# First attention: the exponential of unit u issued ahead of the copy of unit u-3's turned tiles

### What is the reference?

```python
def softmax_with_sink(s, sink):
    m = jnp.maximum(jnp.max(s, axis=-1, keepdims=True), sink)
    p = jnp.exp(s - m)
    return p / (jnp.sum(p, axis=-1, keepdims=True) + jnp.exp(sink - m))

# window_gqa, for a block of 128 queries: the neighbouring blocks' keys and all context keys
p = softmax_with_sink(jnp.concatenate([s_lat, s_ctx], axis=-1), sink_f)
o = einsum('bhgqk,bkhd->bqhgd', p[..., :3*BLOCK], vblk) + einsum('bhgqc,bchd->bqhgd', p[..., 3*BLOCK:], vc)
# context queries: the same against the context keys alone
```

### What was edited?

In ScalarE's loop the call that copies the turned tiles of unit u-3 moves from ahead of unit u's exponential to behind it. The query and key copies of step u stay behind both. No wait and no other engine's program is edited.

```diff
             for u in range(N_UNITS + LEAD):
-                if u >= LEAD:
-                    take_turned(u - LEAD)
                 if u < N_UNITS:
                     n = UNITS[u][2]
                     W = len(keys(n)) * P
...
                     act.wait_ge(*when("nmA", u + 1))
                     act.wait_ge(*when("turnA", u + 1))
                     act.activation(probA[u % 4][:, 0:W + 1], psf[:, a:a + W + 1], ACT.Exp, bias=c[:, 0:1],
                                    accum_out=c[:, 1:2]).then_inc(sem("sA_free"), 1)
+                if u >= LEAD:
+                    take_turned(u - LEAD)
+                if u < N_UNITS:
                     if u in TAKE_AT:
                         take_query(*TAKE_AT[u])
                     if u == KEYS_AT:
```

### What did one profiled run look like?

The page is one execution under the profiler, slowest core; times in us unless marked ns, Lnnn a source line. Parts: engine busy times, 40 slices in busy tenths (PEclk is TensorE's granted clock), DMA queues, the critical chain, the costliest instruction groups (busy, mean ns, idle before and its releaser), DMA issues.

```text
span 2803.5 us, 38699 instructions
## 1 busy us (share of the span) xinstructions
PE 2641.2 (94%) x14444; PEld 2125.2 (76%) x14444; DVE 1274.7 (45%) x1897; ACT 651.8 (23%) x1223; POOL 1326.3 (47%) x862
## 2 busy tenths in 40 slices
PE   7989999999999989889989999999889998899997
PEld 6667777777777768656868888888678887678886
DVE  6941222253222235454354444444676663455455
ACT  2220000031000023577131000000255552211112
POOL 6356555535555553133545333333262221676661
PEclk9999999999999999999999999999899998999998
DMA  5124444434444431000111111111111100222221
GB/s 188 49 79 155 150 144 148 145 102 154 139 146 146 146 128 61 31 1 2 50 41 57 61 61 61 60 60 60 34 43 45 44 31 23 86 95 93 94 97 53
DMA packets 67370, 235.59 MB, mean 84 GB/s; under 512 B 8144, under 2 KB 9552, under 8 KB 67152
## 3 DMA queue, kind: packets, MB, share of 16 engines
q1 hardware_dynamic: 65792, 233.64, 25.2%
q10 hardware_dynamic: 1488, 0.69, 0.1%
HBM read 232.21 MB, written 2.10 MB: 84 GB/s over the span
## 4 chain that ended last, share of the span: by engine, by line
PE 82%; DVE 9%; issue 4%; POOL 2%; ACT 2%; DMA 1%; DVEq 0%; SPq 0%; ACTq 0%; POOLq 0%
PE ps L605 64%; PE ps L1138 2%; PE ps L798 2%; PE ps L1077 2%; PE ps L760 2%; PE ps L1115 2%; PE ps L1003 1%; PE ps L989 1%; POOL X L582 1%; DVE X L2015 1%; PE ps L724 1%; DVE Alo L1615 1%; DMA raw<-in_stream 1%; DVE tmp L1608 1%; PE ps L1069 1%
## 5 line engine op out<-in xcount | busy, mean ns | idle before, releaser
L476 POOL TENSOR_SCALAR whi<-raw 128x1024 fp32r<-128x1024 f32 x332 | 361.3, 1088 | 1165.0 <-DMA raw<-in_stream 1164.7
L478 POOL TENSOR_TENSOR wlo<-raw,whi 128x1024 fp32r<-128x1024 f32 x332 | 807.7, 2433 | 27.7
L605 PE MATMUL ps<-Ahi,whi 128*128 128x512 f32 (+1 forms) x2128 | 730.8, 375 | 37.1 <-DVE Alo L1615 17.7
L605 PE MATMUL ps<-Alo,whi 128*128 128x512 f32 (+1 forms) x2128 | 720.3, 370 | 0.0
L605 PE MATMUL ps<-Ahi,wlo 128*128 128x512 f32 (+1 forms) x2128 | 718.4, 369 | 0.0
L605 PEld LDWEIGHTS ps<-Ahi,whi 128*128 128x128 f32 x2128 | 375.8, 190 | 127.6 <-issue 21.5
L605 PEld LDWEIGHTS ps<-Alo,whi 128*128 128x128 f32 x2128 | 377.1, 191 | 66.6 <-issue 0.7
L605 PEld LDWEIGHTS ps<-Ahi,wlo 128*128 128x128 f32 x2128 | 375.0, 190 | 69.2
L605 PE MATMUL ps<-hhi,whi 128*128 128x512 f32 x1120 | 373.7, 370 | 20.5 <-DVE X L2015 19.3
L605 PE MATMUL ps<-hhi,wlo 128*128 128x512 f32 x1120 | 373.5, 370 | 0.0
L605 PE MATMUL ps<-hlo,whi 128*128 128x512 f32 x1120 | 370.7, 368 | 0.0
(11 more groups left out here) (276 smaller groups left out, 2787.1 us busy)
## 6 DMA issues: line engine op xcount, KB each, us to landing
raw<-in_stream SPq DMA_DIRECT2D x428, 512.0 KB, 3.8
X<-in_xT SPq DMA_DIRECT2D x2, 1024.0 KB, 6.4
arena<-in_dft SPq DMA_DIRECT2D x1, 2048.0 KB, 16.7
out_xT<-X SPq DMA_DIRECT2D x2, 1024.0 KB, 4.3
X<-in_ctxT SPq DMA_DIRECT2D x1, 1024.0 KB, 19.1
w<-in_stream SPq DMA_DIRECT2D x2, 512.0 KB, 4.2
vec<-in_vec SPq DMA_DIRECT2D x1, 364.5 KB, 7.5
arena<-in_fmap SPq DMA_DIRECT2D x1, 256.0 KB, 12.2
```

What stands on the lines that cost most here:

```text
L476: pool.tensor_scalar(whi[:, s, part], raw[:, s, part], 1.0, 1.0, ALU.mult, ALU.mult).then_inc(sem("w_hi"), 1)
L478: pool.tensor_tensor(wlo[:, s, part], raw[:, s, part], whi[:, s, part], ALU.subtract).then_inc(sem("w_split"), 1)
L605: mm = pe.matmul(dst[c], w[:, b % RING, off:off + P], rhs(k, part, c0, n), start=(k == 0 and w is whi and part == 0), stop=(k == kn - 1 an ...
```

### What were the times without the change?

| | |
|---|---|
| time, median of 3 runs | 2805.6 us (2800.45 to 2809.15) |
| time of the profiled execution | 2805.51 us |
| its span | 2803.5 us |
| mean granted TensorE clock | 0.971 of full speed |
| PE busy, share of the span | 2641.2 us (94%) |
| VectorE busy | 1274.7 us (45%) |
| ScalarE busy | 651.8 us (23%) |
| GpSimd busy | 1326.3 us (47%) |

### What was predicted before the run?

The prediction took TensorE, with matmuls in flight for 158.9 of the first attention's 177 us, as nearly full. About 8 us lost to copies plus 3 to queries, less 6 gained, made +5: 2810 us, 8 in 10 within 2799 to 2823.

### Did it help?

Run time went up by 0.69%.

The kernel takes 2825.31 us (median) in place of 2802.02 us, measured beside it: a ratio of 1.0069, interval 1.0057 to 1.0081. The ratio compares fast runs alone: one of the five executions of the changed kernel took 5230.44 us and is left out of it. By the ratio the kernel is slower by about 19 us, as between the two profiled executions (2824.44 against 2805.51 us); the medians lie 23 us apart. The profiled execution took 2824.44 us, with a span of 2822.5 us (2803.5 before).

What follows compares the result with a forecast made beforehand.

Steps and rivals of the forecast that it cites:

- its sum: Over the first attention: about 8 us lost to later copies, 3 us to queries, about 6 us gained, giving +5 us.
- the wait of the value products: First values of a group of four need the last copy: 12 of 24 groups held about 0.3 us each.
- The likeliest case: Whole kernel: a time within 0.3% of the kernel before, chance 0.52.
- What the copy cost the exponential: ScalarE, a five-tile unit: the exponential began behind two copies and could start about 0.45 us earlier.
- The length of 0.3 us: TensorE's hold by the later copy, about 0.3 us where no value product lies between, used for 26 holds.
- The gain of 6 us: TensorE's waits: 5.3 us for the exponential and a little of 12.2 us for GpSimd gained back, about 6 us.
- The fifth transposes: Five-tile units: the next unit's fifth transpose needs the bank the copies empty; 14 of 32 units held 0.3 us.
- The queries of new heads: Query splits, behind both operations, start about 0.3 us later: 12 heads, 3 us lost.

### Why the prediction had the direction of its sum right and the size wrong

The main cause of the loss is one late copy, and above all the wait of the value products for it. The first value product of each group of four units needs the copy of the group's last unit, and the change puts that copy behind an exponential which is often itself waiting for VectorE's maximum. With only this copy put back ahead of the exponential, the kernel took 2808.72 us (1.0015 of before, 1.0004 to 1.0025). With only this copy moved behind, it took 2818.33 us (1.0058), while the whole change costs 1.0069. With the value products moved one step later, so that they do not meet the fresh copy, the changed order took 2807.72 us and the old order 2802.67: of about 19 us some 13 to 14 go with this one wait, though the transposes still waited 6.7 us for copies. In the loop the loss shows as 10.6 us more idle time of TensorE and 12.5 us of longer matmuls at a lower clock.

- **The likeliest case was missed.** The forecast was 2810 us in a range of 2799 to 2823, with a chance of 0.52 for a change within 0.3% and 0.36 for slower by more. The kernel took 2825.31 us, slower by 0.69%, and the median lies 2 us above the range. The sum had the right sign, +5 us, and about a quarter of the size.
- **The wait of the value products was named, but its count and its length were too small.** The prediction put 12 of 24 groups at 0.3 us each, 3.6 us. After the change the value products waited 15 times, 7.0 us in sum, 0.47 us each; before, once, 0.7 us. Call step u the one in which TensorE makes the scores of unit u; the products begin where u is 4k+3. Of the 22 such steps from 7 to 91, ten in which the products were held grew by 0.33 to 0.57 us, 4.8 us in sum. Five more, of five-tile units, grew by 0.79 to 0.81 us, 4.0 us in sum; there the fifth transpose was held by the same last copy, ahead of the products. Three grew by 1.23 to 2.37 us, mixed with other waits and a lower clock; three changed by at most 0.11 us, and step 7 became 0.89 us shorter.
- **What the copy cost the exponential was taken from one place.** The length of 0.3 us came from a stretch of five-tile units where the copies delayed the exponential. Before the change the exponential began 0.27 us after the end of its maximum in the mean of the 96 units, and 0.06 us after the change. But in 12 of the 23 steps in which a group's last unit is copied, it had begun within 0.11 us already. Step 59 (four tiles) follows such a one: the exponential began 0.69 us after the step's first matmul before and 0.70 after, because the maximum decides it. There the swap gave the exponential nothing and made the copy end 1.2 us later. The Trainium skill, TensorE: Matmul & The Clock Gate, Part 1, Architectural detail, says that the queues of ACT and DVE (ScalarE and VectorE) are strict FIFO. The trace agrees for ScalarE: with the exponential first in its program it idled 58 times, 73.7 us, for the maximum, 13 times and 13.1 us before, and the copies stood behind it.
- **The clock was left out of the sum.** The prediction added up waits alone. The loop's 1152 matmuls were in flight for 176.3 us in place of 163.9, 12.5 us more, at a granted clock of 0.89 in place of 0.95. That is more than the idle time added (10.6 us), and the largest term that the sum lacked. In step 72 eight value products took 1.98 us at half clock (1.2 GHz); in the kernel before the same eight took 1.08 at full clock (2.4 GHz). Ahead of it, in step 71, TensorE had stood idle 1.81 us for GpSimd and then 0.61 us for a copy. In the same two steps the kernel before had only the first of these waits, 1.72 us, and kept the full clock; so did the kernel with only the groups' last copies put back, with 1.18 us. The Trainium skill, TensorE: Matmul & The Clock Gate, A second HAM failure mode: psum-queue depth-cycling, tells of a kernel in which TensorE idled for small times between groups of matmuls so often that its clock swung between the two levels. The trace agrees in that the added waits were at most 0.7 us each and the clock of the loop still fell by 0.06. In step 72 the clock went with the last copies in four kernels, and over the loop it came back to 0.95 when the value products were moved out of the way. What brought the single falls about stays open: the clock fell in places in the kernel before as well (0.95 over its loop); with the groups' last copies put back, step 31 ran at half clock behind a wait of 1.51 us for GpSimd, with no copy waited for; and with only those copies late, the four transposes ahead of step 71's wait for a copy already took 0.94 us in place of 0.66.
- **The gain of 6 us did not come.** The prediction counted as gained all 5.3 us of the matmuls' wait for the exponential and a little of the 12.2 us for GpSimd. The first fell by 1.1 us, the second not at all (12.4). The exponential did begin about 0.2 us sooner behind its maximum in the mean of the units, but TensorE's matmuls waited little for it, and that wait shrank by those 1.1 us.
- **The fifth transposes came near their size, in part by luck.** Predicted were 14 x 0.3 = 4.2 us; the transposes waited 5.6 us for copies, in ten waits of 0.56 us. Fewer but longer waits made nearly the same sum, and five of them, 3.2 us, were for a group's last copy, which the value products behind them needed too. With the last copies back ahead, 3.2 us of such waits and a loss of about 0.15% remained, so the term is real, but it is the smaller part.
- **The queries of new heads (3 us predicted)** were not measured alone. The total of the waits on GpSimd, where this would show, hardly rose (12.2 to 12.4 us), and with only the groups' last copies put back, and so the queries still behind both operations, the kernel lost only 0.15%. How these 4 us divide between the fifth transposes, the queries and the clock stays open.

### What carries over to other kernels?

An engine that runs its program in order should do first what is ready first: compare, step by step, when the inputs of two neighbouring operations arrive, before swapping them. Here the copy in half of the groups filled time in which ScalarE had to wait for the maximum, and was free. Look also at who waits for the operation that moves back, and where in the loop; moving that consumer by a step gave back most of the loss. Where short idle times are added to a loop of small matmuls, reckon with the clock as well as with the waits: here the longer matmuls cost as much again.

### What was unexpected of the hardware?

The clock's share. Waits for copies of at most 0.7 us each, 12.6 us in sum, came with a fall of the granted clock from 0.95 to 0.89 over 206 us, and 12.5 us of longer matmuls. With the value products moved by a step, 6.7 us of such waits were left and the clock was 0.95. How the waits bring a single fall about is not shown, as the clock fell in places without them too.
